# The second tile's x issued behind the first tile's squares instead of behind the landing of the queries' weights

**Trace summary.** How to read it: one execution, slowest core, us unless ns; L and a number is a source line. 1 busy time by engine, 2 the same in 40 slices (tenths; PEclk the granted TensorE clock), 3 DMA queues, 4 the chain that set the end, 5 groups by cost and what they waited for, 6 DMA issues and landing times.

```text
span 1923.3 us, 37272 instructions; the slowest of 8 cores (1917.3 to 1923.3 us)
## 1 busy us (share of the span) xinstructions
PE 1848.3 (96%) x11797; PEld 1059.7 (55%) x11797; DVE 1368.0 (71%) x2556; ACT 919.0 (48%) x1569; POOL 176.3 (9%) x166
## 2 busy tenths in 40 slices
PE   4889999999999999999996999999999999999999
PEld 1465555655555555555553766555566555555555
DVE  5776677675795959594964777767658777768684
ACT  3554463553362626262633645545434554546362
POOL 4211011012200000000103110100121000000000
PEclk9899999999999999999998999999999999999999
DMA  9952202209993030303926423021199721211102
GB/s 183 179 108 70 79 26 75 87 2 194 185 172 112 1 112 1 112 1 95 167 85 106 83 69 99 22 75 53 64 186 185 149 76 40 67 49 58 53 19 58
DMA packets 106173, 171.01 MB, mean 89 GB/s; under 512 B 8960, under 2 KB 75776, under 8 KB 105984
## 3 DMA queue, kind: packets, MB, share of 16 engines
q0 software_dynamic: 31856, 63.41, 20.7%
q1 hardware_dynamic: 72832, 104.51, 17.8%
q10 hardware_dynamic: 1296, 0.69, 0.1%
HBM read 197.36 MB, written 34.64 MB: 121 GB/s over the span
## 4 chain that ended last, share of the span: by engine, by line
PE 93%; DMA 3%; DVE 2%; issue 1%; ACT 1%; POOL 0%; DVEq 0%; SPq 0%; ACTq 0%; POOLq 0%
PE ps L595 33%; PE ps L548 18%; PE ps L608 16%; PE ps L581 6%; PE ps L566 6%; PE ps L408 3%; PE ps L421 3%; PE ps L534 2%; PE ps L389 2%; PE ps L435 1%; DMA xr<-xw 1%; PE ps L458 1%; DMA Wq<-wq 1%; PE ps L472 1%; PE ps L447 1%
## 5 line engine op out<-in xcount | busy, mean ns | idle before, releaser
L595 PE MATMUL ps<-hF,Wup 128*128 128x438 bf16 (+3 forms) x3520 | 648.3, 342 | 0.0
L1563 DVE SCALAR_TENSOR_TENSOR acc<-ps,vecs_s,acc 128x436 f32<-128x436 f32 (+3 forms) x880 | 530.1, 650 | 46.2 <-ACT acc L1081 44.1
L1081 ACT ACTIVATE acc<-ps,vecs_s 128x436 f32<-128x436 f32 (+3 forms) x440 | 308.3, 702 | 448.3 <-PE ps L595 441.8
L595 PEld LDWEIGHTS ps<-hF,Wup 128*128 128x128 bf16 x3520 | 341.3, 97 | 293.2
L548 PE MATMUL ps<-hM,Wgp 128*128 128x384 bf16 (+3 forms) x2304 | 394.4, 315 | 3.7 <-ACT th L1071 3.6
L608 PE MATMUL ps<-gT,Wdn 128*128 128x436 bf16 (+3 forms) x1760 | 317.9, 341 | 0.1
L548 PEld LDWEIGHTS ps<-hM,Wgp 128*128 128x128 bf16 x2304 | 223.9, 99 | 127.6 <-issue 8.1
L608 PEld LDWEIGHTS ps<-gT,Wdn 128*128 128x128 bf16 x1760 | 170.1, 97 | 144.2 <-issue 0.2
L1531 DVE SCALAR_TENSOR_TENSOR th<-th,ps 128x384 f32<-128x384 f32 (+3 forms) x288 | 149.1, 518 | 120.9 <-PE ps L566 112.1
L1071 ACT ACTIVATE th<-ps 128x384 f32<-128x384 f32 (+3 forms) x288 | 132.3, 463 | 158.5 <-PE ps L548 118.7
L1581 DVE TENSOR_TENSOR xf<-ps,xf 128x436 f32<-128x436 f32 (+3 forms) x80 | 47.6, 596 | 164.5 <-PE ps L608 164.5
(11 more groups left out here) (138 smaller groups left out, 1567.4 us busy)
## 6 DMA issues: line engine op xcount, KB each, us to landing
Wup<-wup POOLq DMA_DIRECT2D x44, 512.0 KB, 24.4
Wgp<-wgp POOLq DMA_DIRECT2D x16, 1024.0 KB, 33.4
x<-xr SPq DMA_DIRECT2D x72, 192.0 KB, 1.9
Wdn<-wdn POOLq DMA_DIRECT2D x16, 704.0 KB, 58.8
xr<-xw SPq DMA_DIRECT2D x40, 192.0 KB, 3.7
xf<-x SPq DMA_DIRECT2D x32, 218.0 KB, 2.8
x<-xf SPq DMA_DIRECT2D x32, 218.0 KB, 2.2
xf<-x SPq DMA_DIRECT2D x32, 205.0 KB, 3.3
```

The costliest lines, as they stand in the source:

```text
L595: i = t.matmul(ps[:, b, 0:w], lhsT=m.Wup[j][:, gv, kc, :], rhs=m.hF[:, kc, 0:w], start=(kc == 0), stop=(kc == 7))
L1081: a.activation(out=m.acc[:, v % 3, gv, 0:w], in_=ps[:, (2 * v + gv) % 5, 2:2 + w], func=AF.Identity, scale=m.vecs[:, l, 62 + ch * 3 + 2:62 ...
L1563: v.scalar_tensor_tensor(out=acc, in0=ps[:, (2 * q + gv) % 5, k:k + w], scalar=m.vecs[:, l, 62 + ch * 3 + k:62 + ch * 3 + k + 1], in1=acc, ...
```

**Old kernel.**

| | before |
|---|---|
| median of 3 runs | 1926.0 us |
| the profiled execution | 1924.34 us |
| its span, slowest core | 1923.3 us |
| spans of the 8 cores | 1917.3 to 1923.3 us |
| PE (TensorE) busy | 1848.3 us, 96% |
| DVE (VectorE) busy | 1368.0 us, 71% |
| ACT (ScalarE) busy | 919.0 us, 48% |
| POOL (GpSimd) busy | 176.3 us, 9% |
| mean granted TensorE clock by core | 0.989 to 0.993 |

**Task.**

```python
for l in range(DEPTH):                                   # DEPTH = 2, D_MODEL = 1024
    h = rms_norm(x, norm1[l])
    z = h @ w_in[l]
    x_pool, q, k, v, u_s, v_s, gates = jnp.split(z, splits, axis=-1)
    y_a = pool_mixer(x_pool, w_pool[l], pool_scale[l]) @ w_proj_a[l]
    q = apply_rope(rms_norm(q.reshape(B, S, N_Q_HEADS, HEAD_DIM), q_norm[l]), cos, sin)
    k = apply_rope(rms_norm(k.reshape(B, S, N_KV_HEADS, HEAD_DIM), k_norm[l]), cos, sin)
    y_b = swa_attention(q, k, v, sinks[l]) @ w_proj_b[l]
    y_c = spatial_gating(u_s, v_s, w_s[l], b_s[l], sgu_v_norm[l]) @ w_proj_c[l]
    merged = g[:, :, 0] * y_a + g[:, :, 1] * y_b + g[:, :, 2] * y_c      # g = sigmoid(gates)
    x = x + merged @ w_out[l]
    h = rms_norm(x, norm2[l])
    up = causal_dwconv(h @ w_up[l], conv_w[l], conv_b[l])
    gate, val = jnp.split(up, 2, axis=-1)
    x = x + (jax.nn.silu(gate) * val) @ w_down[l]
```

**Modification.** SyncE waits for `a_mn` to reach 8 (ScalarE counts it up with each square; 8 are the first tile's) and not for `d_q`, the landing of `Wq`, before it issues the second tile's x. Nothing else differs.

```diff
@@ -2060,7 +2060,7 @@
         x0, x1 = m.xin[l]
         if l == 0:
             load_x0(0)
-            y.wait_ge(m.d_q, 16)
+            y.wait_ge(m.a_mn, 8)
             for half in range(2):
                 load_xn(n_mix(0, 1), x0, tile_start(0, 1), half)
             y.wait_ge(m.v_h, 8 * (n_mix(l, 1) + 1))
```

**Effect.** The kernel needs nearly the same time, 0.33% less.

| | before | changed |
|---|---|---|
| median | 1925.64 us (7 runs) | 1921.33 us (7 runs) |
| ratio | | 0.9967, 95% interval 0.9956 to 0.9979 |
| span of the profiled execution | 1923.3 us | 1915.9 us |
| spans of the 8 cores | 1917.3 to 1923.3 us | 1912.7 to 1915.9 us |
| q1 (SyncE's transfers), share of 16 engines | 17.8% | 20.4% |

The kernel became faster by 0.33% (0.21 to 0.44), which on 1925.6 us is 6.4 us (4.0 to 8.5). Ratios, here and in the experiments, compare runs in which no die's cores had a lowered clock; medians are over all runs, the slower ones included.

The account below looks back on a forecast made before the run. The first 60 us were taken as bound by what lands when, not by an engine or one wait. Paying 3.5 to 7 us against 3.3 to 3.8 won, taken as +1.2 us, gave 1927.2 us, range 1923.6 to 1930.8.

Parts of the forecast that it names:

- That ScalarE's wait goes and the transposes start 3.3 to 3.8 us sooner: Ahead of the second tile's fourth square: 8.03 us idle goes, transposes start at 53.22 not 56.53, perhaps 0.5 us more.
- the delay of the weights: From 18.23 us x shares the transfer engines, so the queries' weights land at 36.5 to 40 us, not 30.8.
- The 60 to 70% of the prediction: While x takes 68 of 166 GB/s, weights keep about 60%; their remaining 12.6 us take 18 to 21.
- That this delay would be paid one for one: At the queries' projection, begun at 33.25 us: almost no slack, so matmuls start 3.5 to 7 us later.
- Its case for a faster end: Weights keep nearly all their rate beside x: about 1922.5 us; chance of faster 0.13.
- a risk of longer idle time: x takes half or more bandwidth; TensorE's idling lowers the clock on following projections: about 1930.5 us, chance of slower 0.25.

**Why the prediction was wrong.**

It forecast 1927.2 us, 1.2 us slower, in a range down to 1923.6. Measured was 0.9967 of the time before, 6.4 us faster.

**The main cause of the outcome.** The second part of the second tile's x now lands at 36 to 39 us and not at 51 to 54, before ScalarE comes to the fourth square near 45 us. ScalarE's idle stretch there, 8.03 us on core 2 and 4.5 to 8.5 by core, is gone, and with it the delay of all that stands behind it in ScalarE's order: its copies, on which TensorE's transposes wait, and the squares and exponentials of the next block. The proof is the changed kernel with a wait put back at that one place, for a semaphore that rises at 52.4 to 54.3 us: 1.0006 of the time before (0.9996 to 1.0016). x was as early and the transfers were in the same order, and all 6.4 us were gone.

**That ScalarE's wait goes and the transposes start 3.3 to 3.8 us sooner** was right in size. Counted from the first projection they came 3.7 us sooner, in the mean of eight cores (29.4 to 25.7 us): 2.8 us of it is the wait in front of them, and 0.9 had been won before it, part of that by a clock that the forecast did not count.

**The step that failed is the delay of the weights.** The prediction let x take 68 of 166 GB/s from the moment that it was issued, over all of the 12.6 us of weights still to come. It put the queries' weights at 36.5 to 40 us (its own 18 to 21 us behind 18.2 give 36.2 to 39.2) and charged 3.5 to 7 us. They landed at 31.2 us on average, 2.2 us later than before (29.0), and the charge was nothing. What was wrong most is how long the two flows overlap. x's packets did not move until about 4 us after it was issued (core 2: issued at 18.33 us, first packets between 22 and 23), so 8 us were shared and not 12.6. While both moved, in 23 to 31 us, the weights kept 72 to 75% of what they had moved before (core 2: 0.95 of 1.29 MB); the 26% lost there in 8 us are 2.1 us. The 60 to 70% of the prediction were too low, but by less. They came from the profile's GB/s, which count what lands, and weights land as bfloat16 at half the bytes that are read: of the bytes read in those 8 us x had 28% on core 2, and not 41%, and the flow of all bytes read in 18 to 31 us was 325 GB/s before and 331 after. The page before held the clue: software queue 63.41 MB for 20.7% of the engines, hardware queue 104.51 MB for 17.8%, so that a MB of x cost half of what a MB of weights did.

The Trainium skill, DMA: Bandwidth & Descriptors, section "Queues, rings and completion order", says that each engine takes turns between its queues, a packet at a time. The trace agrees: in 23 to 31 us the weights' queue had 494 packets in the profile's count and x's 493, and on every core the two counts are within 3% of each other.

**That this delay would be paid one for one was wrong, because of its size.** The queries' projection started at 33.5 us before and at 33.1 after, behind the projection of keys and values, so weights that landed at 31.2 were still in time: the slack was 4.5 us in the mean before and 1.9 after. With x issued behind the landing of the keys' and values' weights instead, the queries' weights landed at 28.9 us and the time was no better (0.9970 of before, 0.9956 to 0.9983). The mechanism itself is real: with x sent out right behind the first tile's, the queries' weights landed at 34.6 us, their projection started at 35.0, and nearly half of the gain was lost (0.9981 of the time before, 0.9970 to 0.9993; the interval overlaps the changed kernel's).

**What the prediction left out: the stretches behind the wait.** Its case for a faster end, weights that keep nearly all their rate, gave 1922.5 us; the time came out at about 1919.3 because more was won behind the transposes. From transposes to gates the kernel before took 8.4 us and the changed one 7.1, in the mean of the cores; from gates to output projections 68.5 and 67.3. In the first of these it is the granted clock: in 54 to 64 us it was 1.00 on the one core whose TensorE had idled only 1.0 us ahead of the transposes, and this core took 7.1 us; it was 0.66 to 0.83 on the seven that had idled 2.2 to 5.5 us, and they took 7.8 to 9.1. In the changed kernel every core idles 1.0 us, has a clock of 0.94 to 1.00 and takes 7.1 to 7.2 us. With that gap filled by matmuls whose result nobody reads, and nothing else changed, of cores 0 to 3 three took 7.1 us too; on the other one 2.1 us of idle time were left, and it took 8.3 us at a clock of 0.83. The prediction thought of the clock only as a risk of longer idle time, and not as something that the removed idle time gives back. The Trainium skill, TensorE: Matmul & The Clock Gate, section "What's actually happening", says that "the default state is throttled, and activity releases the throttle"; on core 2 the clock stood at 0.66 behind a 3.8 us gap and at 1.00 with the gap filled, so the trace agrees. The cause of the 1.2 us between gates and output projections stays open. On core 2 TensorE's waits there are the same before and after but for 0.3 us, and the clock in 64 to 80 us was 0.79 before and 0.89 after; but in 100 to 132 us the cores' clock is lower after (0.89 to 0.95, before 0.95 to 1.00), and the kernel as a whole gained nothing measurable by the filled gap (0.9994, 0.9982 to 1.0005).

**What else stays open** is how the gain divides between the copies and the squares. With the copies alone moved ahead of the late squares, TensorE took 10.4 us from the pooling matmuls to the gates, where it took 12.7 before and 8.7 with the change. So freeing the copies gave some 2.3 of 4.0 us there, but the whole time was 0.9992 (0.9982 to 1.0003) of before, and the share of the whole gain is within the noise.

**What to carry to other kernels.**

Before you charge a transfer for the bandwidth it takes from others, look when its packets start to move and not when it is issued (here about 4 us later), and count only the bytes that move before the others are wanted; compare bytes read, not the profile's GB/s, wherever a transfer converts its data. Then compare the delay with the slack between landing and first use. A transfer has a date to meet: find the first instruction that waits for it, and issue it anywhere in the window in which it meets that date and the others still meet theirs (here issue at 18 us and at 21 to 23 us gave the whole gain, at 3 us somewhat more than half of it, and at 27 to 31 us none). A wait that leaves TensorE idle can cost more than its own length: here the stretch from 54 to 64 us, behind 2.2 to 5.5 us of idle time, ran at a granted clock of 0.66 to 0.83. But a stretch won back is worth only what is left of it at the end of the kernel, and filling the gap left nothing measurable.

**What was not expected of the hardware.**

With both queues at work the written rate rose from 163 to 195 GB/s in 18 to 31 us at the same DMA share (1.09 and 1.07), which looked like gained bandwidth and is only the other mix of bytes.

A transfer issued by SyncE while the weights were moving showed its first packets only about 4 us later, in the changed kernel (18.33 us, first packets between 22 and 23) and in the one before (30.85, between 34 and 35).

x's second part took 22.7 to 24.1 us when it was issued behind the queries' weights, 18.2 to 19.9 behind the squares (up to 22.4 with ScalarE's wait put back), and 15.9 to 16.8 behind the keys' and values' weights: the same bytes at three speeds, by what else was queued. The packet counts point to the reason. The two queues moved packet for packet, so x was fast where the other queue's packets were small. On core 2 of the kernel before, in 36 to 41 us, x moved 310 packets, 0.47 MB, against 309 of weights, 0.53 MB; with x behind the keys' and values' weights, in 29 to 33 us, it was 535 packets, 0.80 MB, against 527 of only 0.23 MB. The kernel before had such small packets in 29 to 33 us too (793 for 0.57 MB), but x was not moving yet.

Restoring the clock in one stretch did not restore it in the next: with the gap filled, core 2 had 1.00 in 54 to 64 us and took 1.8 us less from transposes to gates, but in 64 to 80 us its clock was 0.79, as before.
